# A streamed transformer layer: each 1 MB weight chunk stored as two 512 KB planes, read by one transfer

**Profile.** One profiled execution on the slowest core, in us unless ns is written; L12 is line 12 of the kernel. 1 busy time (PEld: TensorE's weight loads), 2 busy tenths in 40 slices (PEclk: granted clock), 3 DMA queues, 4 the chain that ended last, 5 costly groups with the idle time before them and its releaser, 6 DMA issues.

```text
span 1023.5 us, 10323 instructions; the slowest of 8 cores (1008.2 to 1023.5 us)
## 1 busy us (share of the span) xinstructions
PE 863.7 (84%) x3902; PEld 683.2 (67%) x3902; DVE 791.4 (77%) x969; ACT 493.7 (48%) x589; POOL 41.6 (4%) x64
## 2 busy tenths in 40 slices
PE   0197797799988978899797869999899999999995
PEld 0176676597866768766575647776677777766773
DVE  3777676768776888847698878888888887887886
ACT  0223223433344423222376436777577777766673
POOL 1000000031000110000000000003000000000001
PEclk9996787899998989979899778999899999999998
DMA  8999999999998998963589699998799999999992
GB/s 266 339 327 314 299 326 303 335 279 338 334 325 304 300 353 282 290 219 124 206 290 355 203 319 348 332 330 328 255 336 336 339 331 331 342 333 326 340 367 102
DMA packets 44482, 309.68 MB, mean 303 GB/s; under 512 B 5648, under 2 KB 5776, under 8 KB 7440
## 3 DMA queue, kind: packets, MB, share of 16 engines
q1 hardware_dynamic: 41616, 298.87, 86.8%
q0 software_dynamic: 2240, 10.00, 3.3%
q10 hardware_dynamic: 576, 0.15, 0.1%
HBM read 306.61 MB, written 2.39 MB: 302 GB/s over the span
## 4 chain that ended last, share of the span: by engine, by line
PE 39%; DMA 32%; DVE 20%; ACT 7%; issue 2%; SPq 0%; DVEq 0%; ACTq 0%
DMA raw<-in_wstream 32%; PE banks L935 10%; DVE wlo L709 9%; PE banks L937 9%; PE banks L936 9%; DVE acc L728 6%; ACT whi L535 4%; PE banks L1208 2%; PE banks L1119 1%; PE banks L1095 1%; PE banks L1094 1%; PE banks L1106 1%; ACT xg L572 1%; PE banks L1154 1%; PE banks L1093 1%
## 5 line engine op out<-in xcount | busy, mean ns | idle before, releaser
L535 ACT ACTIVATE whi<-raw 128x1024 fp32r<-128x1024 f32 x370 | 379.5, 1056 | 377.9 <-DMA raw<-in_wstream 318.9
L709 DVE TENSOR_TENSOR wlo<-raw,whi 128x1024 fp32r<-128x1024 f32 x370 | 446.1, 1242 | 114.1 <-ACT whi L535 109.1
L728 DVE SCALAR_TENSOR_TENSOR acc<-raw,conds,acc 128x512 f32<-128x512 f32 x348 | 238.0, 746 | 28.8 <-DMA raw<-in_wstream 28.4
L935 PE MATMUL banks<-whi,h2h 128*128 128x512 f32 x352 | 150.9, 429 | 22.4 <-DVE wlo L709 21.1
L937 PE MATMUL banks<-whi,h2l 128*128 128x512 f32 x352 | 144.0, 409 | 0.0
L936 PE MATMUL banks<-wlo,h2h 128*128 128x512 f32 x352 | 144.0, 409 | 0.0
L935 PE MATMUL banks<-whi,hx 128*128 128x512 f32 x176 | 77.3, 439 | 34.2 <-DVE hx L820 20.5
L935 PEld LDWEIGHTS banks<-whi,h2h 128*128 128x128 f32 x352 | 69.3, 197 | 45.9 <-DVE wlo L709 26.8
L936 PEld LDWEIGHTS banks<-wlo,h2h 128*128 128x128 f32 x352 | 69.6, 198 | 18.1 <-issue 2.4
L937 PEld LDWEIGHTS banks<-whi,h2l 128*128 128x128 f32 x352 | 69.3, 197 | 17.1
L935 PE MATMUL banks<-whi,fh 128*128 128x512 f32 x176 | 71.9, 408 | 7.6 <-DVE wlo L709 7.2
(11 more groups left out here) (188 smaller groups left out, 1049.9 us busy)
## 6 DMA issues: line engine op xcount, KB each, us to landing
raw<-in_wstream SPq DMA_DIRECT2D x284, 1024.0 KB, 8.8
xg<-in_xkeys POOLq DMA_DIRECT2D x4, 1024.0 KB, 13.0
rpbr<-in_rpb POOLq DMA_DIRECT2D x8, 144.0 KB, 8.2
xs<-in_xown POOLq DMA_DIRECT2D x1, 1024.0 KB, 6.8
out_y<-xs SPq DMA_DIRECT2D x4, 256.0 KB, 2.2
ropek<-in_rope_keys POOLq DMA_DIRECT2D x1, 512.0 KB, 13.0
V<-in_vc POOLq DMA_DIRECT2D x1, 512.0 KB, 18.5
KTt<-in_kcT POOLq DMA_DIRECT2D x1, 512.0 KB, 8.9
```

The costliest lines, as they stand in the source:

```text
L535: A(whi[:, m % HALVES, :], raw[:, n % SLOTS, x * 1024:(x + 1) * 1024], ACT.Copy).then_inc(hi_ready, 1)
L709: W.tensor_tensor(wlo[:, m % HALVES, :], raw[:, n % SLOTS, x * 1024:(x + 1) * 1024], whi[:, m % HALVES, :].bitcast(f32), ALU.subtract).the ...
L728: ins = W.scalar_tensor_tensor(out=a, in0=w, scalar=c, in1=a, op0=ALU.mult, op1=ALU.add)
L935: mm(out, ah, bh, start=first, stop=False)
```

**Old kernel.**

| what | before |
|---|---|
| time, median of 3 runs (lowest, highest) | 1024.72 us (1016.52, 1028.22) |
| profiled execution: time, which is the span of its slowest core | 1023.5 us |
| spans of the 8 cores | 1008.2 to 1023.5 us |
| mean granted TensorE clock, die 0 and die 1 | 0.931, 0.937 |
| busy: PE, PEld, DVE, ACT, POOL | 863.7, 683.2, 791.4, 493.7, 41.6 us |
| bytes moved, mean rate | 309.68 MB, 303 GB/s |
| one weight chunk, issue to landing, median | 8.8 us |

**Computes.**

```python
mod = silu(cond) @ w_mod + b_mod                # 2048 x 12288, one row: shift, scale, gate, twice
h = x * (1 + sc1) + sh1
z = h @ w_in                                    # q, k, v of 8 neighbourhood heads; latent q, kv; rope key
q = rmsnorm(q_lat) @ w_q_b
k_nope, v = split(rmsnorm(kv_lat) @ w_kv_b)
o = concat(neighbourhood_attention(...), latent_attention(...)) @ w_o
x = layernorm(ALPHA * x + g1 * o)
h = x * (1 + sc2) + sh2
gate, up = split(h @ w_gu)                      # 2048 x 11264
f = (silu(gate) * up) @ w_down                  # 5632 x 2048
y = layernorm(ALPHA * x + g2 * f)
```

**Patch.** The array in memory that holds the stream changes its layout, on the host: chunk n was `[128][2048]`, 128 rows of 8 KB, and becomes `[2][128][1024]`, two planes of 128 rows of 4 KB. The transfer of a chunk names both planes, as a source of three dimensions (partition, plane, column), and the place in `raw` is the same: partition p still gets its 2048 columns in the same order. All other operations, waits and the order of the stream stay.

```diff
@@ the loads, on SyncE
                 if n >= SLOTS:
                     sp.wait_ge(*released[n - SLOTS])
-                sp.dma_start(raw[:, n % SLOTS, :], wstream[n]).then_inc(loaded[n % SLOTS], 16)
+                sp.dma_start(raw[:, n % SLOTS, :].rearrange("p (x c) -> p x c", x=2),
+                             wstream[n].rearrange("x p c -> p x c")).then_inc(loaded[n % SLOTS], 16)
                 if s in SUMS:
@@ the layout of the stream, on the host
             out.append(pieces[s[1]][s[2], s[3]])
-    return np.stack(out)
+    return np.stack(out).reshape(len(out), P, 2, 1024).transpose(0, 2, 1, 3)
```

**Estimate beforehand.** The prediction took the kernel to be bound by its weight stream where the change acts. Arithmetic 0, waits 0 and stream 0 to +10 us gave a forecast of 1026 us, range 1012 to 1060.

**Effect.** The kernel now needs 1.1% more time.

The changed kernel takes 1034.37 us (median of 14 runs, lowest 1026.06), the kernel before 1025.77 us (14 runs, lowest 1015.11). The ratio is 1.0106, with a 95% interval of 1.0076 to 1.0135: slower by 1.1%, some 9 to 11 us.

A forecast was written before the change was run, and what follows sets the result against it.

The forecast's parts named there:

- same bytes, same work, only packets more: Weight stream: same bytes to the same places, 36,352 packets more; counts of transfers, waits and arithmetic stay.
- the engines can move 8 KB rows faster, memory shared by the cores sets the pace: At full DMA share: 335 to 344 GB/s, but 367 in the last full slice, so memory shared by eight cores limits.
- that gap would hide the packet's cost: Weight stream: 367 against about 338 GB/s leaves 8% in which a small fixed cost per packet can hide.
- 0 to +10 us: The sum's stream term: added time from more packets, up to 3% of the stream's 328 us on the chain.
- The rival named: Weight stream: fixed packet cost shows in full, 28 ns each, 65 us more DMA time, 1070 us; slower side's chance 0.30.

**Why the prediction held, and where its sum was off.**

**Main cause.** The change doubles the number of packets of the weight stream, and every packet has a fixed cost that is only partly hidden. With arithmetic left out and all eight cores streaming, a 1 MB chunk took 3.058 us in 8 KB packets and 202 ns more in 2 KB packets, 24 packets more on each of 16 DMA engines, 8.4 ns a packet. In 4 KB packets in two planes, 8 packets more an engine, it took 77 ns more by windows inside the stages and 37 by whole stages, a stream slower by 1.2 to 2.5%. The whole kernel lost 1.06% (interval 0.76 to 1.35%), 1025.77 to 1034.37 us. With 2 KB packets (four planes) it lost 3.55% (interval 2.5 to 4.6%). With 4 KB packets and no planes, the mean span of cores 4 to 7 grew by 13 us of 1007, on two chips and at nearly the same granted clock (0.92 to 0.93); with the planes' hops of 512 KB but 8 KB packets it grew by 2.1 us, with a standard error of 1.5. That the cost arises in the DMA engine, and not in memory that reads shorter runs, is likely, as copies from on-chip memory in 4 KB pieces lose 97 ns a chunk as well, but from main memory no run tells the two apart.

**What was forecast.** No real difference, 1026 us, in a range of 1012 to 1060, with 0.57 for within 1% and 0.30 for slower by more. 1034.37 us lies in the range, and the forecast's 1 us more has the right direction. The measured ratio, 1.0106, lies just across the 1% line, though, on the side that had the smaller chance; its interval spans the line.

**Step: same bytes, same work, only packets more.** Right. 36,352 more packets stand in the trace, as computed, and the version with 8 KB rows taken in turn from two blocks 512 KB apart shows that the distance by itself costs nothing clear (2.1 us, standard error 1.5).

**Step: the engines can move 8 KB rows faster, memory shared by the cores sets the pace.** Borne out, but not as memory that all eight share alike. At the end of the kernel before, in 990 to 1000 us, core 6 still streams and core 7 has nothing left to load; cores 0 and 1 both still stream (windows of cores 6, 7, 0 and 1, in this order):

```profile
990.00:1000.00 10.00, 10.00 (x45) 8.04 (x44) 8.87 (x8) 7.82 (x8) 0.00 (x0) 1.00 1.01 421
990.00:1000.00 10.00, 5.46 (x24) 4.06 (x22) 7.05 (x11) 4.18 (x5) 0.51 (x1) 1.00 0.00 0
990.00:1000.00 10.00, 8.76 (x37) 6.47 (x36) 7.34 (x7) 6.72 (x7) 0.00 (x0) 1.00 0.79 265
990.00:1000.00 10.00, 8.99 (x39) 6.93 (x38) 7.03 (x6) 5.88 (x7) 0.00 (x0) 1.00 0.97 337
```

421 GB/s, against 335 to 339 with all cores streaming, while core 1 at a share of 0.97 stays at 337. The stream alone ran at 341 to 345 GB/s from main memory and 418 from on-chip memory. The Trainium skill, page "HBM Reference", section "Specifications (TRN2)", says that two cores share a memory domain and that one streaming alone measures about 425 GB/s; the 421 agrees. That cores 6 and 7 are such a pair fits these windows, and core 2, which reaches 379 GB/s at a share of 0.92 beside a core 3 that has all but stopped (0.06); no run here was made to show it.

**Step that failed: that gap would hide the packet's cost.** The prediction took the 8% between 338 and 367 GB/s as room in which a small cost vanishes, and put its likeliest value at the bottom of its "0 to +10 us". It does not vanish: in 2 KB packets a chunk loses 265 ns on chip, where memory isn't the limit, and still 202 ns from main memory with all cores streaming; in 4 KB packets it is 97 ns and 37 to 86. In these runs the tighter limit of memory did not absorb the cost of the packets. The term was mis-sized: the measured loss is 8.6 us by the medians and 10.9 by the ratio, the top of the 0 to +10 us. Worked out anew as 2.5% of the 328 us that the stream had on the chain of the slowest core it is 8 us, and on the other cores, where that share was 34 to 42% instead of 32, up to 11 us (2.5% of 42% of about 1010 us). That this meets the measured loss is in part luck: with the 1.2% of the whole stages it is 4 to 5 us, and for 2 KB packets, 6.6% of the same shares, 22 to 28 us where 36 to 38 were measured.

**How much of it reached the end.** In the kernel's densest stretch, 800 to 900 us, the chunk grew by 42 ns (335.9 to 331.4 GB/s), against 37 to 77 in the free stream; with 2 KB packets it grew by 148 ns, against 202. Times 284 chunks that is 12 and 42 us, of which 9 to 11 and 36 to 38 reached the end of the kernel. TensorE was 98.4% busy in that stretch before (mean of the cores) and 97.2% after. That compute and stream are nearly level there, so that time lost by one is partly time that the other needed anyway, fits the 335.9 GB/s against the free stream's 341 to 345; it was argued from these rows and not tested apart. With 2 KB packets less is left to hide behind: the stream's share of the chain, a mean of 38% over the cores before and 39% after, rose to 45%, and the kernel lost 3.55%.

**The rival named.** Slower by a fixed cost in full, 28 ns a packet by a queue of tiny packets, 1070 us. Its mechanism is the one that acted; its price was about three times too high. 28 ns came from 0.1% of the span, a figure rounded to one digit, and from packets of 260 bytes; the stream shows 5 to 10 ns. 36,352 packets at 8.4 ns on 16 engines are 19 us of DMA time, of which 9 to 11 reached the end.

**Also not the cause.** SyncE's issue of a chunk grew from 328 to 368 ns. Four planes of 2 KB rows have the same 368 ns and lose three times as much, and 8 KB rows taken in turn from two blocks have 535 ns and lose nothing clear. SyncE waits for slots for 896 of the 1023.5 us (core 6 before), and other transfers are in flight when it issues the next. Nor is it the granted clock: the padded 4 KB pieces lost their 13 us on cores 4 to 7 at a mean granted clock of 0.924 against 0.923 on one chip and 0.927 against 0.929 on the other.

**What to carry to other kernels.**

Price a change of packet size from two sides. The stream's own loss times its share of the chain gives the least: 1.2 to 2.5% of 32 to 42% of the span, 4 to 11 us, where 9 to 11 were measured; for 2 KB packets 22 to 28, where 36 to 38 were measured. The loss of a chunk in the dense stretch times the number of chunks gives the most: 12 us and 42 us. A stream that runs at its memory limit still pays much of a fixed cost per packet. That rows followed each other 512 KB apart cost nothing clear here, but the length of the contiguous run did: 8 KB, 4 KB and 2 KB rows gave 341 to 345, 334 to 335 and 322 GB/s a core.

**What the runs showed of the hardware.**

- A fixed cost per packet that still shows at 2 to 8 KB: 8.4 ns a packet from main memory with eight cores streaming by the step from 8 to 2 KB, 5 to 10 ns by the step to two planes of 4 KB; between on-chip memories 11.0 ns by the step to 2 KB and 12.1 ns by the step to 4 KB pieces.
- The length of SyncE's issue goes by the form of the access and not by the number of packets: 328 ns for 128 rows of 8 KB, 368 ns for two or four planes, 540 ns for padded pieces in place, 535 ns for rows from two blocks in turn. With the 535 ns the kernel lost 2.1 us (standard error 1.5), and cores 4 to 7 still ran at 340 or 341 GB/s.
- Core 6 goes from 348 to 421 GB/s from one stretch of 10 us to the next when core 7 has stopped streaming, while core 1, beside a core 0 that still streams, stays at 337; so rates at a kernel's end don't tell what the middle can reach.
